# Softmax division in attention: reciprocal on VectorE in place of logarithm and exponential on ScalarE

### Which function is being tuned?

```python
s = jnp.einsum('bhqd,bhkd->bhqk', qi, k).astype(jnp.float32) * SCALE
p = jax.nn.softmax(s, axis=-1).astype(v.dtype)      # exp(s) / sum(exp(s))
return jnp.einsum('bhqk,bhkd->bhqd', p, v)
```

### Which lines change?

ScalarE no longer takes part in the division. VectorE takes the reciprocal of the denominators straight from the two accumulators, 64 partitions by up to 512 elements each, into the same float32 buffer, and then multiplies as before. The waits move with it: VectorE now waits for the accumulators and for the buffer, and then for its own reciprocal.

```diff
--- before.py
+++ after.py
@@ -765,23 +765,6 @@
                     *sig("act_out", ("q", l, 0, t), ("psg_read", "q", l, 0, t)))
             starts = [b for b in range(nb) if steps[b][5] and steps[b][1] == 0] + [nb]
             for b in range(nb + 3):
-                if b >= 3 and steps[b - 3][6]:
-                    hp, t = steps[b - 3][0], steps[b - 3][1]
-                    n = TN[t]
-                    freed = R["sc"].before("rden", l, hp, t)
-                    if freed[0] in "kv":
-                        e.wait_ge(*at("stg_out", *freed))
-                    else:
-                        e.wait_ge(*at("sc_read", *freed))
-                    rd = sc("rden", l, hp, t)
-                    for h in range(2):
-                        db = 64 - 64 * h
-                        e.wait_ge(*at("psg", "acc", l, hp, t, h))
-                        e.activation(out=rd[db:db + 64, 0:n], in_=ps("acc", l, hp, t, h)[db:db + 64, 0:n], func=AF.Ln).then_inc(
-                            *sig("act_out", ("den_ln", l, hp, t)))
-                    e.wait_ge(*at("den_ln", l, hp, t))
-                    e.activation(out=rd[:, 0:n], in_=rd[:, 0:n], func=AF.Exp, scale=-1.0).then_inc(
-                        *sig("act_out", ("rden", l, hp, t)))
                 if b < nb:
                     hp, t, pieces, masks, cols, first, last = steps[b]
                     freed = R["p"].before(l, b)
@@ -1009,10 +992,18 @@
                 if b >= 3 and steps[b - 3][6]:
                     hp, t = steps[b - 3][0], steps[b - 3][1]
                     n = TN[t]
-                    e.wait_ge(*at("rden", l, hp, t))
+                    freed = R["sc"].before("rden", l, hp, t)
+                    if freed[0] in "kv":
+                        e.wait_ge(*at("stg_out", *freed))
                     rd = sc("rden", l, hp, t)
                     for h in range(2):
                         pb, db = 64 * h, 64 - 64 * h
+                        e.wait_ge(*at("psg", "acc", l, hp, t, h))
+                        e.reciprocal(out=rd[db:db + 64, 0:n], in_=ps("acc", l, hp, t, h)[db:db + 64, 0:n]).then_inc(
+                            *sig("dve_out", ("rden", l, hp, t, h)))
+                    for h in range(2):
+                        pb, db = 64 * h, 64 - 64 * h
+                        e.wait_ge(*at("rden", l, hp, t, h))
                         e.tensor_tensor(out=QA[pb:pb + 64, hp, tok(t)], in0=ps("acc", l, hp, t, h)[pb:pb + 64, 0:n],
                                         in1=rd[db:db + 64, 0:n], op=ALU.mult).then_inc(
                             *sig("dve_out", ("attn", l, hp, t), ("psg_read", "acc", l, hp, t, h),
```

### What does the profiler show before the change?

How to read it: one execution, slowest core, us unless ns; L and a number is a source line. 1 busy time by engine, 2 the same in 40 slices (tenths; PEclk the granted TensorE clock), 3 DMA queues, 4 the chain that set the end, 5 groups by cost and what they waited for, 6 DMA issues and landing times.

```text
span 4567.3 us, 59848 instructions; the slowest of 8 cores (4532.3 to 4567.3 us)
## 1 busy us (share of the span) xinstructions
PE 3795.3 (83%) x19640; PEld 1823.6 (40%) x19640; DVE 2117.3 (46%) x3626; ACT 1669.7 (37%) x2717; POOL 272.6 (6%) x352
## 2 busy tenths in 40 slices
PE   5676897799967779879987679969998687989995
PEld 2223453444533335334443224434444233544552
DVE  2234547334462454743445344473335344466445
ACT  2545125111256622521135651341124663243124
POOL 1000000001000000101000000000100000001000
PEclk9868998899989989889998889989998888999997
DMA  9552332444115233254324323344430623313301
GB/s 204 125 96 62 73 61 32 65 68 74 29 47 174 66 83 65 39 83 74 51 38 142 111 65 84 53 66 70 74 56 33 184 70 83 65 28 60 52 1 65
DMA packets 220327, 339.43 MB, mean 74 GB/s; under 512 B 10112, under 2 KB 184192, under 8 KB 215424
## 3 DMA queue, kind: packets, MB, share of 16 engines
q0 software_dynamic: 178560, 178.80, 25.7%
q1 hardware_dynamic: 41472, 156.81, 10.2%
HBM read 455.64 MB, written 58.72 MB: 113 GB/s over the span
## 4 chain that ended last, share of the span: by engine, by line
PE 67%; DVE 10%; DMA 10%; ACT 7%; issue 5%; POOL 0%; DVEq 0%; ACTq 0%; SPq 0%; another core or an unknown queue 0%; POOLq 0%
PE PS L462 58%; DMA GK<-w_mod 4%; PE PS L568 3%; DVE X L1167 2%; DVE X L1164 2%; PE PS L475 2%; PE PS L542 2%; DMA X<-mtab 2%; DMA RG<-w_attn_proj 2%; DVE X L1130 1%; DMA RG<-w_mod 1%; ACT SC L780 1%; ACT HM L834 1%; ACT QB L835 1%; PE PS L627 1%
## 5 line engine op out<-in xcount | busy, mean ns | idle before, releaser
L462 PE MATMUL PS<-HM,RG 128*128 128x512 bf16 (+4 forms) x6624 | 1372.2, 362 | 135.1 <-DMA RG<-w_in 78.6
L462 PEld LDWEIGHTS PS<-HM,RG 128*128 128x128 bf16 x6624 | 646.5, 102 | 780.5 <-issue 289.2
L1130 DVE SCALAR_TENSOR_TENSOR X<-PS,DER,X 128x512 f32<-128x512 f32 (+2 forms) x680 | 450.3, 667 | 506.7 <-PE PS L462 506.3
L865 ACT ACTIVATE ZB<-PT 128x512 bf16<-128x512 bf16 (+2 forms) x544 | 305.6, 562 | 724.1 <-DVE PT L1181 707.2
L1181 DVE TENSOR_SCALAR PT<-PS,CST 128x512 bf16<-128x512 f32 (+2 forms) x544 | 362.8, 667 | 424.4 <-PE PS L462 422.9
L462 PE MATMUL PS<-ZB,GK 128*128 128x512 bf16 (+2 forms) x2176 | 420.9, 354 | 39.7 <-DVE X L1130 25.9
L1028 DVE TENSOR_TENSOR GK<-GK,X 128x1024 bf16<-128x1024 bf16 (+1 forms) x260 | 163.8, 636 | 450.0 <-ACT GK L800 448.1
L821 ACT ACTIVATE PT<-PS 128x512 bf16<-128x512 f32 (+1 forms) x272 | 144.4, 531 | 567.8 <-PE PS L462 552.6
L462 PE MATMUL PS<-ZB,RG 128*128 128x512 bf16 (+2 forms) x1632 | 331.3, 349 | 0.5 <-DVE PT L1181 0.5
L462 PEld LDWEIGHTS PS<-ZB,GK 128*128 128x128 bf16 x2176 | 212.4, 100 | 245.9 <-issue 65.0
L800 ACT ACTIVATE GK<-PS 128x1024 bf16<-128x1024 f32 (+2 forms) x248 | 236.9, 965 | 163.2 <-PE PS L542 163.1
(11 more groups left out here) (119 smaller groups left out, 3797.0 us busy)
## 6 DMA issues: line engine op xcount, KB each, us to landing
X<-mtab SPq DMA_DIRECT2D x128, 448.0 KB, 3.5
GK<-w_mod POOLq DMA_DIRECT2D x79, 512.0 KB, 6.3
RG<-w_in POOLq DMA_DIRECT2D x72, 512.0 KB, 10.8
RG<-w POOLq DMA_DIRECT2D x48, 512.0 KB, 8.0
GK<-w POOLq DMA_DIRECT2D x48, 512.0 KB, 12.7
xs<-X SPq DMA_DIRECT2D x9, 2048.0 KB, 6.9
X<-xs SPq DMA_DIRECT2D x9, 2048.0 KB, 19.1
QB<-w POOLq DMA_DIRECT2D x32, 512.0 KB, 8.2
```

The costliest lines, as they stand in the source:

```text
L462: mm = e.matmul(ps(*name)[:, 0:n], lhsT=lhs(w, kc), rhs=rhs(w, kc), start=(kc == 0), stop=(kc == nk - 1))
L865: e.activation(out=HID[k % 2][:, fc, 0:TN[t]], in_=pt("w1", l, g, t, fc)[:, 0:TN[t]], func=AF.Square).then_inc(*sig("act_out", ("ff", l, g ...
L1130: e.scalar_tensor_tensor(out=xt(t)[:, oc, :], in0=ps(*name)[:, 0:TN[t]], scalar=der(kind, t, oc), in1=xt(t)[:, oc, :], op0=ALU.mult, op1=A ...
```

### How fast was the old version?

| | before |
|---|---|
| time, median of 2 runs | 4,574.54 us (4,563.05 to 4,586.03) |
| the profiled execution: its time, its span | 4,569.05 us, 4,567.3 us |
| TensorE matmul busy (share of the span) | 3,795.3 us (83%) |
| VectorE busy | 2,117.3 us (46%) |
| ScalarE busy | 1,669.7 us (37%) |
| spans of the 8 cores | 4,532.3 to 4,567.3 us |
| granted TensorE clock, mean of each core | 0.907 to 0.914 |

### Did it help?

Run time went up by 5.4%.

The kernel became slower: the ratio to the kernel before is 1.0536 with a 95% interval of 1.0503 to 1.0568. The medians over all runs, 5,186.69 us (11 runs) and 4,638.65 us before (10 runs), hold many runs in which the cores of a die had a lower granted clock; every ratio leaves those out, and without them the change took 4,810.84 to 4,820.38 us.

What follows compares the result with a forecast made beforehand. No engine is full in attention; the loop's order bounds it. Chain growth of 243 us (large tiles) and 40 us (256-query tiles), perhaps a sixth hidden, nets about plus 235 us: 4,810 us, range 4,690 to 4,960.

Steps and rivals of the forecast that it cites:

- The size: At each 512-query tile's end in attention, VectorE's two added reciprocals take 6.9 us, against 688 ns for one multiply.
- The sum: Chain ahead of attention's multiplies: 6.9 minus 1.8 us for each of 48 large tiles, 243 us; 16 of 256 queries, 40.
- ScalarE's relief: Two logarithms and an exponential leave ScalarE, 1.8 us per 512-query tile; with later steps' slack this hides perhaps a sixth.
- the slack of the following steps: Slack in the steps after a tile's division hides, together with ScalarE's lighter load, perhaps a sixth of the added chain.
- two gates: Accumulator banks come free only after division, TensorE already waiting 108.3 us; next masks and projection-bank copies queue behind VectorE's reciprocals.
- The other side: Reciprocal at the multiply's pace: chain 1.4 us instead of 1.8, about 4,520 us; chance of within 2% was 0.14.
- half of VectorE's wait for ScalarE: If the reciprocal ran at the multiply's pace, half of VectorE's 104.6 us wait for ScalarE's result in attention would go.

### Why was the prediction right, and where a step was not?

The forecast was 4,810 us, slower by 5%; the change took 4,811 to 4,820 us, a ratio of 1.0536 (1.0503 to 1.0568), or 245 us more.

The main cause is the duration of VectorE's reciprocal in a queue that TensorE depends on. A reciprocal of 64x512 elements takes 3,355 ns and two of them stand in one piece at the end of each tile of 512 queries, 48 times per run. With a plain copy (689 ns) in the reciprocal's place and all else unchanged, the kernel took 0.9959 of the time before. With half-size reciprocals (1,755 ns) it took 1.0238.

The size. The forecast's sum takes 6.9 us for a tile's two reciprocals, which is five times the 688 ns of VectorE's multiply on the same shape for each. No row and no run shows that term or the factor in it; it was the author's estimate. What the runs showed in its place is 6.7 us, 3,355 ns for each, 4.9 times the multiply, and that the estimate came so close is luck. Per added element the reciprocal costs 6.25 ns, (3,355 - 1,755) / 256, and the multiply 1.04 ns, (688 - 422) / 256, a sixth of it.

The sum. The forecast put 283 us more into the chain ahead of the multiply (243 for large tiles, 40 for those of 256). By the durations measured it is 279 (235 and 37, and 7 for four tiles of 192 queries that the forecast left out). TensorE's wait on that multiply grew by 268 us on one core, from 107.6 to 375.3.

The step that failed is the last of the sum, that ScalarE's relief and the slack of the following steps hide perhaps a sixth. In the wait they hid 11 us of 279. ScalarE's relief shows nowhere: with plain copies the chain was 27 us shorter than before the change, and the kernel gained 19. Half-size reciprocals surface in full, 128 us of time for 123 us of added duration. The time grew by 245 us, seven eighths of the 279, for other reasons, two terms that the forecast left out. Inside attention TensorE's busy time rose by 54 us on the same core (689.9 to 743.8), as the granted clock went from 0.82, 0.90, 0.89 and 0.91 in the four stages to 0.74, 0.79, 0.78 and 0.78. Outside it some 50 us came back, while TensorE's waits for two weights fell from 81.7 us to 28.4. Together, 268 + 54 - 50 is 272, and this core's span grew by 273; the kernel's time grew by less because its slowest core before was another one, 26 us longer. That the net came out within 10 us of the 235 forecast is luck too.

The mechanism. The forecast named two gates, the accumulator's bank and the work behind the division in VectorE's order, and made its sum from the first. Both are there, and opening the first alone brings little. With the first multiply put between the two reciprocals, so that the bank comes free 3.3 us sooner, TensorE's wait for it fell by 139.5 us and the ratio only to 1.0496: 68 us went into waits for VectorE to empty the projections' bank, and 35 into waits for weights. With the old division kept on ScalarE and idle reciprocals added behind the multiplies, the kernel took 1.0692; waits for those bank copies rose from 29.7 to 183 us, and the wait on the multiply, which that run did not leave alone, from 108.1 to 179.9. When the mask and the bank copies were also let in between the two halves of the division, the time fell to 4,701.9 us, about 1.03 of before (one run). The rest of that loss was not taken apart by a run; in its trace it stands as the wait on the multiplies, 246.2 us.

The other side. Had the reciprocal run at the multiply's pace, the forecast said, the time would be about 4,520 us, 1.2% faster. The plain copy is that case, and it gained 0.4%: half of VectorE's wait for ScalarE did not turn into time.

### What carries over to other kernels?

Price an operation by its measured duration on the engine that is to run it before it is moved there; a busy share of 46% on the target says nothing about one long instruction in an order that another engine waits on. Where a slow instruction can't be avoided, ask what stands behind it in the queue and let that pass first, in pieces no longer than the work the other engine has ahead. The wait that the profile names is the first gate, and opening it alone may only show the next.

### What did the runs show of the hardware?

VectorE's float32 reciprocal took 3,355, 1,755, 1,355 and 955 ns for 512, 256, 192 and 128 elements on 64 partitions, which is 6.25 ns per element beyond some 155 ns; it took the same from the accumulators as from the on-chip buffer (3,355 and 3,347 ns). After a gap of 5.38 us TensorE did eight matmuls in 3.39 us that took 1.89 before it. Over the four attention stages of one core it stood 269 us more and was busy 54 us more with all but the same matmuls, at granted clocks of 0.74 to 0.79 in place of 0.82 to 0.91. So the loss inside attention stands in two places, as waiting and as longer matmuls; that the one brings the other no run shows.
